# A hybrid layer step on eight cores: the last down projection in four column stretches, its last outputs stored in gathered pieces

## The chip, the cores and the metric

The kernel runs on all 8 cores of one Trainium2 chip, each core with the same program and its own half sequence and sample group. The metric is the device time in microseconds of the slowest core, from the first to the last instruction and what lies around it; the time of a kernel is the median of its runs.

## The reference, cut to what matters

One layer: a mixer, a cross attention and a convolutional feed forward, each with a residual, then a norm over the 2048 channels of every token. The change touches the very end: the last of six groups of the product with `w_d`, the residual add and the final norm.

```python
def rmsnorm(x, g):
    xf = x.astype(jnp.float32)
    y = xf * lax.rsqrt(jnp.mean(xf * xf, axis=-1, keepdims=True) + EPS)
    return (y * g.astype(jnp.float32)).astype(x.dtype)

def conv_ffn(hn, prev, w_g, w_u, c_w, c_b, w_d):
    gc, new_prev = causal_conv(hn @ w_g, prev, c_w)
    return (jax.nn.silu(gc + c_b) * (hn @ w_u)) @ w_d, new_prev
...
    h = h + cross_attn(rmsnorm(h, nx), mk, mv, w_xq, w_xo)
    f, ffn_new = conv_ffn(rmsnorm(h, nf), ffn_prev, w_fg, w_fu, fc_w, fc_b, w_fd)
    return h + f, conv_new, s_new, ffn_new
...
    y_prompt = rmsnorm(hp, norm_final)
    y_sample = rmsnorm(hs, norm_final)
```

## The kernel before, in words

Everything lies channel by channel: a core has 1092 token columns (64 sample tokens, 4 of overlap, 1024 prompt tokens) and 2048 channels as 16 blocks of 128 partitions. `RH` [128, 16, 1092] in float32 is the residual stream, `RB` holds the bf16 activations of the feed forward, and `RA` held its normed input, which nothing reads any more once the last sample weights are done. Each engine's program is written out by hand, with semaphores between engines: `up` counts a step and `at` gives the semaphore and value to wait for. All engines work in order.

The down projection goes in six groups of the 44 blocks of `w_d`'s rows. The first five groups (`pe_d`) make one output block after another over all 1092 columns; VectorE adds each from PSUM to `RH`. The sixth group is `pe_last` (lines 1238 to 1255), and it goes by column stretches instead, so that the final norm of one stretch can run beside the matmuls of the next. `CLAST` (line 41) gives the stretches: columns 0 to 420, 420 to 840 and 840 to 1092. For stretch t and output block dm:

- TensorE makes 8 matmuls into the least recently used of six PSUM banks (`turn6`). The weights are four slabs of four output blocks each, loaded once and read in each stretch. In stretch 0 it waits for each slab at its first block. `pool_slab` (line 2416) issues a slab's load when space for it is free, which for the last slab is when the group before has finished with its own last one.
- VectorE (`dve_last`, line 2387) adds the bank to `RH` in place (`L1778`).
- ScalarE (`act_last`, line 1758) squares the block: blocks 0 and 1 go straight into the accumulators `accf` and `acce`, the others into one of four buffers `sq2`.
- GpSimd (`pool_last`, line 2491) adds the buffers to the two accumulators by turns. In the last stretch it stops after block 11; TensorE sums the last four squares itself.

`pe_total(t)` (line 1222) sums over partitions by multiplying the accumulators with a matrix of ones, in float32, into bank 6 or 7. For a stretch that is not the last it comes after block 3 of the next stretch (`TOTAL_AT`). `act_total(t)` (line 1750) turns the sum into a reciprocal root with Ln and Exp, in the same bank. `dve_y(t, dm)` (line 2381) then scales block dm by that and the gain, in place in `RH` (`L1784`). Where VectorE does so is written in `LAST_Y` (lines 43 and 44): the scalings of stretch 0 behind the adds 5 to 15 of stretch 1; scalings 0 to 9 of stretch 1 behind adds 6 to 15 of stretch 2; then scalings 10 to 15 of stretch 1 and all sixteen of stretch 2 after the last add.

SP stores four scaled blocks at a time (`sp_rest`, line 2569) to `y_all` [2048, 1092] as soon as they are done; in the last stretch the sixteen blocks go in five transfers of 4, 4, 3, 3 and 2 blocks, three from SP and two from ScalarE's queue (line 1774). In `y_all` a row is a channel, so one contiguous piece is one channel's columns of a stretch: 1680 bytes for 420 columns, 1008 for 252. At the very end SP waits for all stores.

The few lines that set the order on VectorE:

```python
        for t, (a, b) in enumerate(CLAST):
            for dm in range(KC):
                dve.wait_ge(*at('l', t, dm))
                ...
                TT(RH[:, dm, a:b], BK[bank['l', t, dm]][:, 0:b - a], RH[:, dm, a:b], ADD)...
                for y in LAST_Y.get((t, dm), []):
                    dve_y(*y)
        for dm in range(10, KC):
            dve_y(1, dm)
        for dm in range(KC):
            dve_y(2, dm)
```

Of the kernel before, what the change touches and what calls it, by code (L numbers as in the profile page):

```python
# [14 lines left out]
KC = 16  # L15
# [22 lines left out]
MEM_AT = list(range(36, 84, 3))  # L38
RSP = [(0, 148, 0, 364), (148, 296, 1, 364), (296, 444, 2, 364), (444, 956, 4, 0), (956, 1092, 3, 364)]
RS_OF = [0, 0, 0, 1, 2]  # L40
CLAST = [(0, 420), (420, 840), (840, 1092)]
TOTAL_AT = 3
LAST_Y = {(1, dm): [(0, y) for y in ys] for dm, ys in zip(range(5, 16), ([0, 1], [2], [3, 4], [5], [6, 7], [8], [9, 10], [11], [12, 13], [14], [15]))}
LAST_Y.update({(2, dm): [(1, dm - 6)] for dm in range(6, 16)})
C3L = [(64, 407), (407, 750), (750, 1092)]
JOIN = 21
DJOIN = 3
# [246 lines left out]
def write_program(plan):  # L294
# [10 lines left out]
    def dout(name, shape):  # L305
        return nc.dram_tensor(name, shape, F32, kind="ExternalOutput").ap()
# [25 lines left out]
    w_fgu = din("w_fgu", [FC, 128, 2 * KC * 128])  # L332
    w_fd = din("w_fd", [22, 128, 4096])

    y_all = dout("y_all", [D, NT])
    o_conv = dout("o_conv", [128, 8 * 34])
    o_gla_p = dout("o_gla_p", [128, 1024])
    o_ffn = dout("o_ffn", [128, FC * 34])
# [138 lines left out]
    ub = place_at("ub", [128, NT], F32, Eo + 8768)  # L477
    sq2 = [place_at("sq2%d" % i, [128, 512], F32, Eo + 2048 * i) for i in range(4)]
    acce = place_at("acce", [128, NT], F32, Eo + 8768)
    asm = place_at("asm", [128, 20, 64], BF16, Eo + 13152)  # L480
    Rz, roff = stack(OFF["accf"], [("gs4", [128, 4, 64], F32), ("cc4", [128, 4, 64], F32), ("ub4", [128, 4, 64], F32)])
    gs4, cc4, ub4 = Rz["gs4"], Rz["cc4"], Rz["ub4"]
# [103 lines left out]
    def done_with(key):  # L586
        used.append(index[key])
        return 'used', index[key]
# [633 lines left out]
    def pe_total(t):  # L1222
        a, b = CLAST[t]
        own = 6 + t % 2
        claim([own], 'rsl', t)
        if t == 2:
            pe.wait_ge(*at('y', 0, KC - 1))
        e = 12 if t == 2 else KC
        pe.wait_ge(*at('accl', t, e - 2))
        mm(BK[own][:, 0:b - a], onesf[:, :], accf[:, a:b], True, False)  # L1230
        pe.wait_ge(*at('accl', t, e - 1))
        i_ = mm(BK[own][:, 0:b - a], onesf[:, :], acce[:, a:b], False, t < 2)
        for dm in range(e, KC):
            pe.wait_ge(*at('sql', t, dm))
            i_ = mm(BK[own][:, 0:b - a], onesf[:, :], sq2[dm % 4][:, 0:b - a], False, dm == KC - 1)
        i_.then_inc(*up('pe_fin', ('rsl', t)))

    def pe_last():
        f0 = FG[-1][0]
        pe.wait_ge(*at('aslot', FC - 1))  # L1240
        for t, (a, b) in enumerate(CLAST):
            n = b - a
            for dm in range(KC):
                key = ('fd', fd_at[-2] + dm // 4)
                w = slab_tile(key)
                j = dm % 4
                bk = turn6('l', t, dm)
                if t == 0 and j == 0:
                    pe.wait_ge(*at('slab', index[key]))
                for k in range(8):  # L1250
                    i_ = mm(bk[:, 0:n], w[:, k, j * 128:(j + 1) * 128], aslot(f0 + k)[:, a:b], k == 0, k == 7)
                i_.then_inc(*up('pe_fin', ('l', t, dm), *([done_with(key)] if t == 2 and j == 3 else [])))
                if dm == TOTAL_AT and t > 0:
                    pe_total(t - 1)
        pe_total(2)


    def act_rstd(tag, bs, chunks, ln_out, rs_out, sem, out):
# [499 lines left out]
    def act_last():  # L1758
        for t, (a, b) in enumerate(CLAST):
            for dm in range(KC):  # L1760
                act.wait_ge(*at('free', 'l', t, dm))
                if dm >= 6 or (t > 0 and 2 <= dm):
                    act.wait_ge(*at('accl', *((t, dm - 4) if dm >= 6 else (t - 1, dm + 8 if dm >= 4 else dm + 12))))
                if dm < 2:
                    act.activation(out=(accf, acce)[dm][:, a:b], in_=RH[:, dm, a:b], func=AF.Square).then_inc(*up('act_fin', ('sql', t, dm)))
                else:
                    act.activation(out=sq2[dm % 4][:, 0:b - a], in_=RH[:, dm, a:b], func=AF.Square).then_inc(*up('act_fin', ('sql', t, dm)))
                if dm == TOTAL_AT + 1 and t > 0:
                    act_total(t - 1)
        act_total(2)  # L1770
        a, b = CLAST[2]
        for d0, d1 in ((4, 8), (11, 14)):
            act.wait_ge(*at('y', 2, d1 - 1))
            act.dma_start(out=y_r[:, d0:d1, a:b], in_=RH[:, d0:d1, a:b]).then_inc(*up('outa', ('y4', 2, d0)))


    def TT(out, a, b, op):
# [603 lines left out]
    def dve_y(t, dm):  # L2381
        a, b = CLAST[t]
        if dm == 0:
            dve.wait_ge(*at('rl', t))
        STT(RH[:, dm, a:b], RH[:, dm, a:b], gains[:, GI['fin'], dm:dm + 1], BK[6 + t % 2][:, 0:b - a], MUL, MUL).then_inc(*up('dve_fin', ('y', t, dm)))

    def dve_last():
        for t, (a, b) in enumerate(CLAST):
            for dm in range(KC):
                dve.wait_ge(*at('l', t, dm))  # L2390
                if t == 0:
                    dve.wait_ge(*at('free', 'd', len(FG) - 2, dm))
                TT(RH[:, dm, a:b], BK[bank['l', t, dm]][:, 0:b - a], RH[:, dm, a:b], ADD).then_inc(*up('dve_fin', ('free', 'l', t, dm)))
                for y in LAST_Y.get((t, dm), []):
                    dve_y(*y)
        for dm in range(10, KC):
            dve_y(1, dm)
        for dm in range(KC):
            dve_y(2, dm)


    next_slab = [0]
# [88 lines left out]
    def pool_last():  # L2491
        for t, (a, b) in enumerate(CLAST):
            for dm in range(KC):
                if 2 <= dm < (12 if t == 2 else KC):
                    acc = (accf, acce)[dm % 2]
                    pool.wait_ge(*at('sql', t, dm))
                    pool.wait_ge(*at('sql', t, dm - 2) if dm < 4 else at('accl', t, dm - 2))
                    pool.tensor_tensor(out=acc[:, a:b], in0=acc[:, a:b], in1=sq2[dm % 4][:, 0:b - a], op=ADD).then_inc(*up('pool_fin', ('accl', t, dm)))
# [64 lines left out]
    def sp_rest():  # L2563
        sp.wait_ge(*at('accf', 15))
        sp.dma_start(out=pcg[:, :, :], in_=cffn_d.rearrange("p (j r) -> p j r", j=FC)).then_inc(*up('pcg', ('pcg',)))
        sp.wait_ge(*at('gtl', FC - 1))
        sp.wait_ge(*at('gtls', len(BATCH) - 1))
        sp.dma_start(out=o_ffn.rearrange("p (j r) -> p j r", j=FC), in_=gtl[:, :, :]).then_inc(*up('out', ('o_ffn',)))
        for t, (a, b) in enumerate(CLAST):
            for d0, d1 in ((0, 4), (4, 8), (8, 12), (12, 16)) if t < 2 else ((0, 4), (8, 11), (14, 16)):  # L2570
                sp.wait_ge(*at('y', t, d1 - 1))
                sp.dma_start(out=y_r[:, d0:d1, a:b], in_=RH[:, d0:d1, a:b]).then_inc(*up('out', ('y4', t, d0)))
        for name in ['out', 'outa', 'ogp', 'ocv', 'mst0', 'mst1', 's0b0', 's0b1', 's0b2', 's0b3']:
            sp.wait_ge(cnt.sem[name], cnt.n[name])

# [166 lines left out]
```

## Time and profile before

| what | us |
|---|---|
| median of 3 runs | 1957.08 |
| lowest and highest run | 1928.41, 1961.92 |
| the profiled execution, its own time | 1925.2 |
| its span on core 6, the slowest | 1924.1 |
| spans of cores 0 to 7 | 1922.6, 1914.8, 1921.5, 1916.2, 1914.7, 1921.3, 1924.1, 1918.4 |
| TensorE busy on core 6 | 1860.4 |

The profile is of one execution. Its times count in microseconds from the first instruction of each core. PE is TensorE, PEld its weight loads, DVE VectorE, ACT ScalarE, POOL GpSimd, SP SyncE; L1784 is line 1784 of the kernel, often that of a helper, so the tiles (out<-in) tell what is meant. A float32 matmul shows as two records. A row of a stretch gives start:end, its length, then for each engine its busy time with the number of instructions (PE, PEld, DVE, ACT, POOL), the granted TensorE clock as a share of full speed, the busy share of the core's 16 DMA engines (above 1 where transfers overlap on an engine), and the GB/s that they moved. A landing is the time from the issue of a transfer to its completion.

### The profile page before, as it was taken

The page shows a single profiled execution, that of the slowest core. Times are in us where ns is not written, and L with a number is a line of the kernel's source. Part 1 is how long each engine was busy: PE and PEld are TensorE (multiplying, and loading weights), DVE is VectorE, ACT ScalarE, POOL GpSimd, SP SyncE. Part 2 cuts the span into 40 slices and gives each one's busy share as a digit, 9 for nine tenths or more (in the row PEclk, how much of TensorE's full clock was granted, in tenths as well). Part 3 has the DMA queues.
Part 4 walks back from the last instruction along what each step waited for, and adds up shares of the span by engine and source line. Part 5 has one row for each costly group of instructions (what it writes and reads, how often), then busy time and mean ns, then how long its engine had stood idle before and what let it go on. Part 6 is the DMA issues. An engine that isn't in the chain of part 4 may idle for free.

```text
span 1924.1 us, 35401 instructions; the slowest of 8 cores (1914.7 to 1924.1 us)
## 1 busy us (share of the span) xinstructions
PE 1860.4 (97%) x14228; PEld 1210.4 (63%) x14252; DVE 898.3 (47%) x1441; ACT 497.1 (26%) x786; POOL 305.4 (16%) x360
## 2 busy tenths in 40 slices
PE   6899999999999999989999999999999999999996
PEld 3566766777766664645666666666666666666654
DVE  4773355556333334447453343434445345544347
ACT  5663332233112332246111101210122012211023
POOL 1000000212100010001212211220122012222133
PEclk9999999999999999999999999999999999999998
DMA  9946598988967499997789889788777778777726
GB/s 245 227 97 132 105 211 214 183 157 151 165 178 159 86 153 155 148 172 135 132 132 151 149 144 162 142 149 153 137 136 134 140 134 153 138 133 144 135 45 187
DMA packets 59919, 288.64 MB, mean 150 GB/s; under 512 B 6464, under 2 KB 13168, under 8 KB 37616
## 3 DMA queue, kind: packets, MB, share of 16 engines
q0 software_dynamic: 37680, 225.67, 68.8%
q1 hardware_dynamic: 18848, 55.61, 9.0%
q10 hardware_dynamic: 3232, 5.10, 0.8%
q8 instruction: 116, 1.90, 0.4%
q14 instruction: 43, 0.35, 0.1%
HBM read 489.06 MB, written 22.96 MB: 266 GB/s over the span
## 4 chain that ended last, share of the span: by engine, by line
PE 87%; DMA 5%; DVE 4%; issue 2%; ACT 1%; POOL 0%; DVEq 0%; ACTq 0%; SPq 0%; POOLq 0%
PE pa L591 48%; PE pb L591 33%; PE pd L591 3%; PE pc L591 3%; DMA s_ws<-w_fgu 2%; DMA s_stg<-x_all 2%; DMA s_ws<-w_xo 1%; DVE s_accf L1778 1%; DVE s_RH L1784 1%; DMA s_ws<-w_fd 1%; DMA s_ws<-w_xm 1%; DVE s_RH L1778 0%; DVE s_acc L1778 0%; DVE s_scr L1812 0%; ACT s_stgp L1333 0%
## 5 line engine op out<-in xcount | busy, mean ns | idle before, releaser
L591 PE MATMUL pa<-s_RA,s_ws 128*128 128x364 bf16 (+3 forms) x3872 | 594.3, 311 | 1.5 <-DMA s_ws<-w_k 1.5
L591 PEld LDWEIGHTS pa<-s_RA,s_ws 128*128 128x128 bf16 x3872 | 364.9, 97 | 204.8 <-issue 4.8
L591 PE MATMUL pb<-s_RA,s_ws 128*128 128x364 bf16 (+3 forms) x2432 | 366.5, 308 | 6.2 <-DMA s_ws<-w_fgu 3.1
L591 PEld LDWEIGHTS pb<-s_RA,s_ws 128*128 128x128 bf16 x2432 | 225.4, 97 | 131.8 <-issue 12.2
L591 PE MATMUL pb<-s_RB,s_ws 128*128 128x364 bf16 (+4 forms) x1440 | 228.1, 314 | 3.9 <-DMA s_ws<-w_fd 1.8
L591 PE MATMUL pa<-s_RB,s_ws 128*128 128x364 bf16 (+4 forms) x1440 | 226.6, 313 | 0.0
L591 PEld LDWEIGHTS pb<-s_RB,s_ws 128*128 128x128 bf16 x1440 | 138.2, 97 | 84.1 <-issue 7.4
L591 PEld LDWEIGHTS pa<-s_RB,s_ws 128*128 128x128 bf16 x1440 | 139.5, 97 | 77.9
L1778 DVE TENSOR_TENSOR s_gs<-pb,s_rstdf 128x686 f32<-128x686 f32 (+1 forms) x65 | 57.0, 903 | 259.3 <-PE pb L591 254.6
L1784 DVE SCALAR_TENSOR_TENSOR s_cc<-s_gs,s_cf,s_cc 128x1026 f32<-128x1026 f32 (+3 forms) x176 | 139.7, 832 | 70.5 <-ACT s_cc L1692 67.4
L1778 DVE TENSOR_TENSOR s_RH<-pb,s_RH 128x686 f32<-128x686 f32 (+5 forms) x114 | 95.1, 852 | 130.0 <-PE pb L591 130.0
L1778 DVE TENSOR_TENSOR s_RH<-pa,s_RH 128x686 f32<-128x686 f32 (+4 forms) x112 | 94.2, 860 | 117.0 <-PE pa L591 116.9
L2487 POOL TENSOR_TENSOR s_RB<-s_ub,s_cc 128x1092 bf16<-128x1092 f32 (+1 forms) x44 | 106.8, 2427 | 35.0 <-DVE s_ub L1778 24.3
L2416 POOL DMA_DIRECT2D s_ws<-w_fgu x65 | 35.4, 545 | 452.0 <-PE pa L591 416.4
L1695 ACT ACTIVATE s_cc<-s_cc 128x1092 f32<-128x1092 f32 (+1 forms) x44 | 47.9, 1088 | 131.8 <-DVE s_cc L1784 131.8
L1778 DVE TENSOR_TENSOR s_ub<-pa,s_rstdf 128x686 f32<-128x686 f32 (+1 forms) x65 | 56.9, 903 | 34.4 <-PE pa L591 34.4
L1778 DVE TENSOR_TENSOR s_t<-pa,s_rstd 128x364 f32<-128x364 f32 x72 | 38.0, 533 | 57.8 <-PE pa L591 55.6
L591 PE MATMUL pa<-s_memTt,s_ws 128*128 128x256 bf16 x512 | 58.5, 273 | 1.5 <-DVE s_t L1778 1.5
L1692 ACT ACTIVATE s_cc<-s_gs,s_cf 128x1092 f32<-128x1092 f32 (+1 forms) x44 | 56.0, 1273 | 8.8 <-DVE s_gs L1781 6.9
L1688 ACT COPY s_gtl<-s_gs 128x2 f32<-128x2 f32 x44 | 8.3, 189 | 186.1 <-DVE s_gs L1778 186.1
L591 PEld LDWEIGHTS pa<-s_memTt,s_ws 128*128 128x128 bf16 x512 | 49.6, 98 | 8.6 <-issue 2.3
L2416 POOL DMA_DIRECT2D s_ws<-w_fd x32 | 17.6, 550 | 216.7 <-PE pa L591 215.5
(389 smaller groups left out, 1818.8 us busy)
## 6 DMA issues: line engine op xcount, KB each, us to landing
s_ws<-w_fgu POOLq DMA_DIRECT2D x65, 1024.0 KB, 10.5
s_ws<-w_fd POOLq DMA_DIRECT2D x32, 1024.0 KB, 10.6
s_ws<-w_xo POOLq DMA_DIRECT2D x16, 1024.0 KB, 15.0
s_ws<-cache_mem_k POOLq DMA_DIRECT2D x16, 1024.0 KB, 12.7
s_ws<-cache_mem_v POOLq DMA_DIRECT2D x16, 1024.0 KB, 12.0
s_ws<-w_conv POOLq DMA_DIRECT2D x24, 512.0 KB, 7.3
s_RH<-x_all SPq DMA_DIRECT2D x16, 546.0 KB, 12.3
s_s0b<-state_gla SPq DMA_DIRECT2D x16, 512.0 KB, 7.9
```

Source lines behind the costliest of these rows:

```text
L591: return pe.matmul(out, lhsT=lhsT, rhs=rhs, start=first, stop=last, skip_group_check=True)
L1688: act.copy(out=gtl[:, fc, 32:34], in_=gs[:, NT - 2:NT]).then_inc(*up('act_ffn', ('gtl', fc)))
L1692: act.activation(out=cc[:, lo:NT], in_=gs[:, lo:NT], func=AF.Identity, scale=fcw[:, 2, fc:fc + 1], bias=fcb[:, fc:fc + 1]).then_inc(*up('a ...
L1695: act.activation(out=cc[:, lo:NT], in_=cc[:, lo:NT], func=AF.Silu).then_inc(*up('act_ffn', ('cc', fc)))
L1778: return dve.tensor_tensor(out=out, in0=a, in1=b, op=op)
L1784: return dve.scalar_tensor_tensor(out=out, in0=a, scalar=s, in1=b, op0=op0, op1=op1)
L2416: pool.dma_start(out=slab_flat(i), in_=slabs[i][1]).then_inc(*up('slab%d' % (i % NSLAB), ('slab', i)))
L2487: pool.tensor_tensor(out=aslot(fc)[:, lo:NT], in0=ub[:, lo:NT], in1=cc[:, lo:NT], op=MUL).then_inc(*up('pool_ffn', ('aslot', fc)))
```

## The change

The last down projection goes in four column stretches of 308, 280, 252 and 252. `LAST_Y` is written by a rule: behind adds 6 to 15 of a stretch stand scalings 0 to 9 of the stretch before, and behind adds 0 to 5 of stretches 2 and 3 stand scalings 10 to 15 of the stretch before that one. Scalings 10 to 15 of the last stretch but one and the sixteen of the last follow the last add, as before. Stretches 0 and 1 are scaled and stored as they were, to `y_all`, which now has 588 columns. Stretches 2 and 3 are scaled into a new tile `yst` [128, 2, 16, 252], which lies where `RA` was, and stored to a new output `y_end` of the same form, so that the 3 or 4 blocks of a transfer touch in each partition on both sides (4032, 3024 or 2016 bytes); the host puts the two outputs together. The third and fourth total use banks 6 and 7 a second time and wait for the last scaling of the stretch that used it.

```diff
-CLAST = [(0, 420), (420, 840), (840, 1092)]
+CLAST = [(0, 308), (308, 588), (588, 840), (840, 1092)]
+LASTT = len(CLAST) - 1
+NY, NE = 588, 252
 TOTAL_AT = 3
-LAST_Y = {(1, dm): [(0, y) for y in ys] for dm, ys in zip(range(5, 16), ([0, 1], [2], [3, 4], [5], [6, 7], [8], [9, 10], [11], [12, 13], [14], [15]))}
-LAST_Y.update({(2, dm): [(1, dm - 6)] for dm in range(6, 16)})
+LAST_Y = {(t, dm): [(t - 1, dm - 6)] if dm >= 6 else [(t - 2, dm + 10)] for t in range(1, LASTT + 1) for dm in range(KC) if dm >= 6 or t >= 2}
...
-    y_all = dout("y_all", [D, NT])
+    y_all = dout("y_all", [D, NY])
+    y_end = dout("y_end", [128, 2, KC, NE])
...
+    yst = place_at("yst", [128, 2, KC, NE], F32, RAo)
...
-        if t == 2:
-            pe.wait_ge(*at('y', 0, KC - 1))
-        e = 12 if t == 2 else KC
+        if t >= 2:
+            pe.wait_ge(*at('y', t - 2, KC - 1))
+        e = 12 if t == LASTT else KC
...
-        act_total(2)
-        a, b = CLAST[2]
+        act_total(LASTT)
         for d0, d1 in ((4, 8), (11, 14)):
-            act.wait_ge(*at('y', 2, d1 - 1))
-            act.dma_start(out=y_r[:, d0:d1, a:b], in_=RH[:, d0:d1, a:b]).then_inc(*up('outa', ('y4', 2, d0)))
+            act.wait_ge(*at('y', LASTT, d1 - 1))
+            act.dma_start(out=y_end[:, 1, d0:d1, :], in_=yst[:, 1, d0:d1, :]).then_inc(*up('outa', ('y4', LASTT, d0)))
...
-        STT(RH[:, dm, a:b], RH[:, dm, a:b], gains[:, GI['fin'], dm:dm + 1], BK[6 + t % 2][:, 0:b - a], MUL, MUL).then_inc(*up('dve_fin', ('y', t, dm)))
+        STT(RH[:, dm, a:b] if t < 2 else yst[:, t - 2, dm, :], RH[:, dm, a:b], gains[:, GI['fin'], dm:dm + 1], BK[6 + t % 2][:, 0:b - a], MUL, MUL).then_inc(*up('dve_fin', ('y', t, dm)))
...
-            dve_y(1, dm)
+            dve_y(LASTT - 1, dm)
         for dm in range(KC):
-            dve_y(2, dm)
+            dve_y(LASTT, dm)
...
-            for d0, d1 in ((0, 4), (4, 8), (8, 12), (12, 16)) if t < 2 else ((0, 4), (8, 11), (14, 16)):
+            for d0, d1 in ((0, 4), (4, 8), (8, 12), (12, 16)) if t < LASTT else ((0, 4), (8, 11), (14, 16)):
                 sp.wait_ge(*at('y', t, d1 - 1))
-                sp.dma_start(out=y_r[:, d0:d1, a:b], in_=RH[:, d0:d1, a:b]).then_inc(*up('out', ('y4', t, d0)))
+                if t < 2:
+                    sp.dma_start(out=y_r[:, d0:d1, a:b], in_=RH[:, d0:d1, a:b]).then_inc(*up('out', ('y4', t, d0)))
+                else:
+                    sp.dma_start(out=y_end[:, t - 2, d0:d1, :], in_=yst[:, t - 2, d0:d1, :]).then_inc(*up('out', ('y4', t, d0)))
```

The remaining lines of the diff only put `LASTT` where the number 2 stood, in `pe_total`, `pe_last` and `pool_last`, and join the outputs on the host.

## Rows read from the trace of the kernel before

**Rows 1.** The page, its first line.

```profile
span 1924.1 us, 35401 instructions; the slowest of 8 cores (1914.7 to 1924.1 us)
```

**Rows 2.** Chain that ended last, from 1842 us on (start us, us, what).

```profile
1842.22 4.26 PE pb L591 x24
...
1870.62 1.41 PE pc L591 x4
...
1889.93 2.58 PE pa L591 x24
1892.51 1.51 PE pd L591 x4
```

**Rows 3.** Timeline, core 6 (start us, us, engine, line, operation).

```profile
1874.87 1.28 ACT L1754 ACT_TABLE_LOAD   x1
...
1905.03 1.86 PE L591 MATMUL pc<-s_sq,s_onesf 128*128 128x252 f32 x8
1905.11 4.02 DVE L1784 SCALAR_TENSOR_TENSOR s_RH<-s_RH,s_cf,pd 128x420 f32<-128x420 f32 x7
...
1907.46 0.39 ACT L1756 ACTIVATE pc<-s_rstdf 128x252 f32<-128x252 f32 x1
1909.05 6.28 DVE L1784 SCALAR_TENSOR_TENSOR s_RH<-s_RH,s_cf,pc 128x252 f32<-128x252 f32 x16
```

**Rows 4.** Output transfers: ScalarE's issues, their landings, then the landings of SP's eleven.

```profile
L1774 ACTq DMA_DIRECT2D y_all<-s_RH x2: 384/388/392, 1912.3 to 1914.6; - x2
...
DMA to landing us min/median/max: 9.0/9.2/9.4
...
DMA to landing us min/median/max: 3.9/5.7/8.7
```

**Rows 5.** Stretches: core 6 (five), core 7 (two), core 0; then core 7's timeline.

```profile
1882.00:1884.00 2.00, 2.00 (x13) 1.11 (x12) 2.00 (x5) 1.06 (x2) 1.45 (x3) 1.00 1.05 337
1908.00:1912.00 4.00, 0.00 (x0) 0.00 (x0) 4.00 (x11) 0.00 (x0) 0.00 (x0) 0.70 1.08 234
1914.00:1916.00 2.00, 0.00 (x0) 0.00 (x0) 1.33 (x4) 0.00 (x0) 0.00 (x0) 0.50 1.08 225
1918.00:1920.00 2.00, 0.00 (x0) 0.00 (x0) 0.00 (x0) 0.00 (x0) 0.00 (x0) 0.50 1.10 329
1922.00:1924.00 2.00, 0.00 (x0) 0.00 (x0) 0.00 (x0) 0.00 (x0) 0.00 (x0) 0.50 0.20 57
...
1908.00:1912.00 4.00, 0.00 (x0) 0.00 (x0) 0.22 (x1) 0.00 (x0) 0.00 (x0) 0.50 1.12 217
1916.00:1918.00 2.00, 0.00 (x0) 0.00 (x0) 0.00 (x0) 0.00 (x0) 0.00 (x0) 0.50 0.08 16
...
1914.00:1916.00 2.00, 0.00 (x0) 0.00 (x0) 1.27 (x4) 0.00 (x0) 0.00 (x0) 0.50 1.08 336
...
1901.94 6.28 DVE L1784 SCALAR_TENSOR_TENSOR s_RH<-s_RH,s_cf,pc 128x252 f32<-128x252 f32 x16
```

**Rows 6.** Weight loads of the last down projection: last issue, landings of six.

```profile
L2416 POOL DMA_DIRECT2D s_ws<-w_fd x1: 527/527/527, 1842.8 to 1842.8; - x1
...
DMA to landing us min/median/max: 7.8/10.5/14.4
```

**Rows 7.** Groups by line and shape, 1842 to 1926 us (busy us, mean ns).

```profile
L2498 POOL TENSOR_TENSOR s_accf<-s_accf,s_sq 128x420 f32<-128x420 f32 x14 | 15.0, 1075 | 15.6 <-ACT s_sq L1767 15.6
L1778 DVE TENSOR_TENSOR s_RH<-pb,s_RH 128x420 f32<-128x420 f32 x17 | 10.1, 592 | 10.3 <-PE pb L591 10.3
...
L1778 DVE TENSOR_TENSOR s_RH<-pa,s_RH 128x252 f32<-128x252 f32 x9 | 3.6, 413 | 0.1
```

**Rows 8.** State stores (sixteen, one), and the packets of SP's queue.

```profile
DMA to landing us min/median/max: 2.7/5.3/11.4
...
o_gla_p<-s_Sst SPq DMA_DIRECT2D x1, 512.0 KB, 7.3
...
q1 hardware_dynamic: 18848, 55.61, 9.0%
```

More of the change, by code:

```diff
@@ L1231, in pe_total @@
         pe.wait_ge(*at('accl', t, e - 1))
-        i_ = mm(BK[own][:, 0:b - a], onesf[:, :], acce[:, a:b], False, t < 2)
+        i_ = mm(BK[own][:, 0:b - a], onesf[:, :], acce[:, a:b], False, t < LASTT)
         for dm in range(e, KC):
@@ L1251, in pe_last @@
                     i_ = mm(bk[:, 0:n], w[:, k, j * 128:(j + 1) * 128], aslot(f0 + k)[:, a:b], k == 0, k == 7)
-                i_.then_inc(*up('pe_fin', ('l', t, dm), *([done_with(key)] if t == 2 and j == 3 else [])))
+                i_.then_inc(*up('pe_fin', ('l', t, dm), *([done_with(key)] if t == LASTT and j == 3 else [])))
                 if dm == TOTAL_AT and t > 0:
                     pe_total(t - 1)
-        pe_total(2)
+        pe_total(LASTT)
     def act_rstd(tag, bs, chunks, ln_out, rs_out, sem, out):
@@ L2493, in pool_last @@
             for dm in range(KC):
-                if 2 <= dm < (12 if t == 2 else KC):
+                if 2 <= dm < (12 if t == LASTT else KC):
                     acc = (accf, acce)[dm % 2]
@@ L2725 @@
         sl = slice(16 * c, 16 * c + 16)
-        y = r["y_all"].T
+        y = np.concatenate([r["y_all"].T, r["y_end"].reshape(128, 2, KC, NE).transpose(1, 3, 2, 0).reshape(2 * NE, D)])
         y_prompt[seq, half * 1024:(half + 1) * 1024] = y[68:NT]
```

## The prediction, made blind

> **What bounds the kernel now.** I read the page first, for the span of 1924.1 us on core 6, the slowest [rows 1]. Nothing ahead of the last down projection is edited, so only what follows it can move. The chain in order of time shows where that stretch starts (1842.2, the first group of 420 columns) and that the TensorE holds the chain with the inner totals among its matmuls until past 1894 [rows 2]. Then I read the timeline of the end [rows 3]: the last norm total leaves the TensorE at 1906.9 and ScalarE has the reciprocal root at 1907.85, but VectorE still scales 420-wide blocks of the stretch before until 1909.13 and starts the last sixteen at 1909.05. They end at 1915.33, 8.8 us before the span's end, and nothing but output transfers is under way after that.
>
> The landings [rows 4] say what these are: ScalarE's last transfer is issued at 1914.6 and lands after 9.0 us, at 1923.6, 0.5 us before the span's end. The best of SP's output transfers, all of which but three carry 840 KB in 1680-byte pieces, lands after 3.9 us. So 9.0 us for 378 KB are a queue, not a latency. The stretches show it: core 6's DMA engines are full (share 1.08) in 1908 to 1912 and in 1914 to 1916 and move 234 and 225 GB/s; from 1918 they move 329 at a share of 1.10 [rows 5]. Its neighbour, core 7, writes 217 GB/s from 1908 to 1912 and next to nothing after 1916, when core 6 speeds up. Core 0 is at 336 already in 1914 to 1916. So two neighbours share about 450 GB/s of writing, one alone gets 330 to 336 with these pieces, and the slowest core's tail is a backlog of writes. (That cores 6 and 7 pair up and their time axes coincide is inferred from these rates.)
>
> **TensorE, first three stretches.** A group of 24 matmuls takes 4.26 us at 420 columns and 2.58 at 252 [rows 2]: 177.5 and 107.5 ns a matmul, or 2.5 ns plus 0.417 ns a column. So 308 columns cost 130.8 and 280 cost 119.2 ns; the stretches take 128 each: 16.75, 15.25, 13.76, 13.76 us. The total columns are the same, and the 128 added matmuls cost 128 x 2.5 ns = 0.3 us. The inner totals took 1.41 and 1.51 for two of 420 [rows 2]; now there are three, of 308, 280 and 252, about 1.03, 0.94 and 0.85, or 0.1 less. Together the TensorE ends 0.2 us later. Weight loads stay under it: the 252-wide stretch ran at 107.5 ns with one load for each matmul already, and the new widths are no smaller.
>
> The clock stays: the granted clock is 1.00, the 2.4 GHz level, while matmuls run [rows 5] (1882 to 1884), and no gap is added between them.
>
> **Weights.** The first stretch is shorter, so its last slab (output blocks 12 to 15) is wanted earlier: at 1842.2 + 12 x 1.047 = 1854.8 instead of 1859.3. It is issued at 1842.8; the six such loads of this end land after 7.8 to 14.4 us [rows 6]. This one has no other load ahead of it, so I take the best, 1850.6. Cover of 4.2 us is left, and I cost it at nothing; after 14.4 us it would stall the TensorE by 2.4.
>
> **VectorE, ScalarE, GpSimd.** Seven scalings of 420 columns take 4.02 us and sixteen of 252 take 6.28 [rows 3], a pitch of 0.56 and 0.39. Adds take 592 ns at 420 columns and 413 at 252 [rows 7]; the overlap of neighbours, 0.08, taken off, their pitch is 0.51 and 0.33. Between these, 308 and 280 give 0.39 and 0.36 for an add and 0.45 and 0.42 for a scaling. Per output block VectorE then has at most 0.36 + 0.45 = 0.81 us against 0.95 of the TensorE in the second stretch, 0.33 + 0.45 = 0.78 and 0.33 + 0.42 = 0.75 against 0.86 in the third and fourth. Today the last stretch has 0.33 + 0.56 = 0.89 against 0.86. GpSimd's adds take 1.07 us at 420 [rows 7], against 1.42 of the TensorE; even if they shrank by half the ratio of the columns only, they would take 0.93 (308), 0.89 (280) and 0.86 (252) against 1.05, 0.95 and 0.86. ScalarE has one square a block and keeps that pace today. The first reciprocal root needs a table load of 1.28 us [rows 3]; VectorE, whose first scaling comes behind its add 6, waits about 1 us there, and adds 7 and on wait behind that; with six banks between it and the TensorE and 0.14 us won per block, it is made good. SP issues four transfers more, each hidden, since it does nothing else. The new wait of the third total is for scaling 15 of the first stretch, done some 12 us before; that of the fourth for scaling 15 of the second, done some 8 us before. Both cost nothing. Above the 0.2 us, then, the 16 added adds, squares and scalings are hidden.
>
> **Start and end of the last scalings.** The total of the last stretch leaves the TensorE at 1907.1, the root is there at 1908.1. VectorE has add 15 and six scalings of 252 instead of 420 behind it: 1905.3 + 6 x 0.39 = 1907.7. It is free first, so ScalarE's root is what is late, and the sixteen scalings run from 1908.15 to 1914.4 (6.28 us, as now). That is 0.9 us earlier. The last issues come at 1913.8 and 1914.5.
>
> **The write queue.** This is the larger term. Today 840 KB, the last quarter of the 420-wide stretch, are issued when its last scaling ends, at 1909.1 [rows 3], and stand ahead of the last 2016 KB. Afterwards it is 504 KB at about 1907.7, and the quarters before it at 1900.4, 1903.8 and 1906.1; each is 0.516 MB, at first one in 3.4 us, 152 GB/s, so even 225 GB/s leaves no queue until 1906. The delays around the bytes: 0.86 MB in 3.9 us are 2.5 us at 340 GB/s and 1.4 without bytes. The last stretch of core 6 moves 57 x 2 = 0.11 MB, so its last byte goes near 1922.4 and is reported landed 1.2 us later, at 1923.6. So 1.2 lie behind the bytes, and 0.2 or somewhat more ahead; I take 0.5.
>
> From 1906.6 core 6 has 0.516 + 0.516 + 2.064 = 3.10 MB left. Core 7 is 7.1 us ahead (its sixteen scalings start at 1901.94 [rows 5] against 1909.05), so it starts its own 3.10 MB at 1899.5; part of the time alone, at a mean of some 260 GB/s, it has 1.26 MB left at 1906.6. Both at 225 give 1912.2 for core 7. Core 6 then has 1.84 MB left; at 335 GB/s its last byte goes at 1917.7. Pieces of 1680 bytes reached 337 at a share of 1.05 [rows 5] (1882 to 1884), pieces of 1008 bytes 329 at 1.10, so larger pieces do a little more per share: 350 seems the least that 4 KB would give at 1.10, and I take it: 1917.5, landed at 1918.7.
>
> For a 4 KB store the trace has only the state rows: 512 KB, 2.7 us at best, 11.4 at worst, and 7.3 for another of 512 KB [rows 8]. That parts which touch on both sides are merged into one piece is shown by the packets of SP's queue: 18848 is what comes out if a state row of four 1 KB parts is one packet [rows 8]. Were the new stores 1008-byte pieces all the same, 335 GB/s would hold, and the end moves by 0.2 us.
>
> The span then ends at 1918.7 + 0.5 = 1919.2, a gain of 4.9 us: 0.9 from VectorE and 4.0 from the queue. The bounds: with today's 8.3 us from the last scaling to the last landing the gain is 0.9; with a last landing 2.7 us after its issue at 1914.5, the least of any 512 KB store, it is 6.4. I stay above the middle, since the shared rate is read from the same transfers at the same place.
>
> The Trainium skill, in "HBM Reference", Specifications, has the two cores of a pair share about 716 GB/s, 358 each when both stream. This trace's pair stays at 234 + 217 = 451 GB/s with its 1.0 to 1.7 KB pieces [rows 5], so for before the trace disagrees, and the measurement decides; for 4 KB pieces no row decides.
>
> **Against the clock of the runs.** The profiled execution took 1925.2 us, 1.1 more than its span [rows 1]; it would become 1920.3. The timed runs are 1928.4, 1957.1 and 1961.9: a spread of 33.5 us lies over a gain below 7. I take the gain off the median: 1957.1 - 4.9 = 1952.2. A difference below 2% (39 us) is about what a measurement of this kernel can't tell from none.
>
> **Rivals.**
> A, the writes stay slow to the end, at 230 GB/s: 3.10 MB take 13.5 us from 1906.6, landed at 1921.3; span 1921.8, gain 2.3, time 1954.8. For it: eight microseconds at 225 to 234. Against: core 6 speeds up when its neighbour ends [rows 5]. 20%.
> B, 4 KB pieces lift the shared limit, and the queue is empty when the last transfer is issued: landing 2.8 us after 1914.5, span 1917.8, gain 6.3, time 1950.8. For it: the best state store, 2.7 us. Against: the pair has moved no more than 451 where both write. 12%. "HBM Reference" of the Trainium skill, by its 358 a core, would have this one.
> C, slower: the new output lies at 32,256 bytes from partition to partition, a run of its own for each, and HBM writes of that form are slow. At the pace of the 7.3 us row ((7.3 - 1.4) us for 0.524 MB, 89 GB/s) the 4.13 MB from 1900.9 on end at 1947.3, landed at 1948.5, span 1949.0, 24.9 us slower, time 1982.0. It decides from 3.10 MB / (1922.4 - 1906.6) = 196 GB/s: below that the kernel is slower than before. For it: the slow state rows. Against: they stood in the middle of the kernel, beside weight loads, and the best one did not suffer. 5%.
> D, the last slab comes as late as 14.4 us after its issue: a stall of 2.4, gain 2.5, time 1954.6. 5%.
> The forecast itself, a gain of 3 to 6 us: 58%.
>
> **Numbers.** Apart from C the gain lies between 0.9 and 6.4 us, but the time is taken from runs that differ by more. The low end is the profiled execution less the best gain, 1918.8, and a little below, 1917; the high end is the slowest run with the least gain, 1961. Only C, 5%, and a run outside those seen lie beyond. Faster by over 2%: 0.03, since only the draw of runs could give it; slower by over 2%: 0.02, C with such a draw; within 2%: 0.95.
>
> **What would show it.** The last stretch's down matmuls end within 0.3 us of before; its first scaling starts at 1908.1 to 1908.3, right behind ScalarE's root, where before it stood behind VectorE's own work; SP's queue has 18656 packets and ScalarE's 2592; the last issue is at 1914.5 and the last landing near 1919, under 5 us from its issue; core 6 is at 225 GB/s and then above 330. It is wrong if the writes stay under 260 GB/s after the neighbour ends, if the TensorE waits for weights near 1855, or if the last scalings start later than 1908.5.

## The result, and the profile after

Timed beside the kernel before, the changed kernel takes 0.9957 of its time, with a 95% interval of 0.9944 to 0.9969: of some 1926 us that is 8.3 us less, between 6.0 and 10.8. Its six runs have a median of 1918.76 us (lowest 1917.40), those of before, now six, 1927.41 (lowest 1923.87). Two of the first three runs of before, 1957.08 and 1961.92, and two of the six of the changed kernel, 2094.91 and 2185.65, belong to slower executions into which both kernels fall now and then and that the comparison leaves out; the median of 1957.08 was not the usual time of before. The profiled execution took 1917.4 us.

The page of the kernel after, its first line, and the packets of SP's and ScalarE's queues:

```profile
span 1916.3 us, 35858 instructions; the slowest of 8 cores (1906.7 to 1916.3 us)
...
q1 hardware_dynamic: 18656, 55.61, 8.9%
q10 hardware_dynamic: 2592, 5.10, 0.8%
```

The span is 7.8 us shorter than in [rows 1], and the packets are the forecast ones, so the gathered stores do merge. Not all of the 7.8 us is the change's. The chain that ended last, from the start of the first stretch (start us, us, what):

```profile
1840.87 3.14 PE pb L594 x24
...
1902.37 0.86 PE pa L594 x8
1903.23 2.57 PE pd L594 x12
```

The stretch begins at 1840.87 here and at 1842.22 in [rows 2], though nothing ahead of it was edited: 1.35 us of the 7.8 are a difference between two executions. In the profiles of the experiments below, where nothing ahead of it was edited either, it begins anywhere from 1841.9 to 1847.1. So I compare the tail, the span less the start of the first stretch: 81.9 us before, 75.4 after, 6.5 less. On the TensorE the down matmuls end 62.36 us after the stretch's start (1903.23); from [rows 2] and [rows 3] it was about 62.1. The end of the timeline, core 6:

```profile
1903.67 2.79 DVE L1786 SCALAR_TENSOR_TENSOR s_yst<-s_RH,s_cf,pc 128x252 f32<-128x252 f32 x7
...
1903.92 1.86 PE L594 MATMUL pd<-s_sq,s_onesf 128*128 128x252 f32 x8
...
1906.35 0.38 ACT L1759 ACTIVATE pd<-s_rstdf 128x252 f32<-128x252 f32 x1
1906.84 6.29 DVE L1786 SCALAR_TENSOR_TENSOR s_yst<-s_RH,s_cf,pd 128x252 f32<-128x252 f32 x16 [0.37 <-ACT pd L1759]
```

VectorE is done with the scalings left over at 1906.46, waits 0.37 us for the root and ends at 1913.13, 72.26 us after the stretch's start against 73.11 before [rows 3]: 0.85 us earlier. Then the stores: ScalarE's two, with their landings, then the landings of SP's seven into `y_end`, and two stretches of core 6 (columns as in [rows 5]):

```profile
L1776 ACTq DMA_DIRECT2D y_end<-s_yst x2: 338/338/338, 1910.1 to 1912.4; - x2
...
DMA to landing us min/median/max: 2.4/2.5/2.7
...
DMA to landing us min/median/max: 2.3/2.6/3.4
...
1910.00:1912.00 2.00, 0.00 (x0) 0.00 (x0) 2.00 (x7) 0.00 (x0) 0.00 (x0) 0.50 0.86 355
1912.00:1914.00 2.00, 0.00 (x0) 0.00 (x0) 1.13 (x3) 0.00 (x0) 0.00 (x0) 0.50 0.95 368
```

[rows 4] had 9.0 to 9.4 us for ScalarE's two; now every one of these nine lands within 3.4 us of its issue, and the DMA engines are no longer full. From the last scaling's end to the span's end it was 8.8 us, now 3.2. That is 5.6 us of the 6.5; the queue is gone, not shortened.

### The profile page after: what moved, and what is told of

The parts are those of the page before. It is cut to its first block, busy times and chain, and to the rows that moved or that the text cites. A ratio compares the mean times of both kernels' runs of the same rounds, so it can differ in the third digit from the quotient of the medians.

```text
span 1916.3 us, 35858 instructions; the slowest of 8 cores (1906.7 to 1916.3 us)
## 1 busy us (share of the span) xinstructions
PE 1859.6 (97%) x14384; PEld 1222.5 (64%) x14384; DVE 904.0 (47%) x1473; ACT 500.7 (26%) x804; POOL 308.6 (16%) x374
## 4 chain that ended last, share of the span: by engine, by line
PE 88%; DMA 5%; DVE 3%; issue 2%; ACT 1%; POOL 0%; DVEq 0%; ACTq 0%; SPq 0%; POOLq 0%
PE pa L594 48%; PE pb L594 34%; PE pc L594 3%; PE pd L594 3%; DMA s_stg<-x_all 2%; DMA s_ws<-w_fgu 1%; DMA s_ws<-w_xo 1%; DMA s_ws<-w_conv 1%; DVE s_acc L1780 1%; DVE s_accf L1780 1%; DMA s_ws<-w_xm 1%; DVE s_RH L1780 0%; DVE s_yst L1786 0%; DVE s_scr L1814 0%; DMA s_pcg<-cache_ffn 0%
## 5 line engine op out<-in xcount | busy, mean ns | idle before, releaser
L594 PEld LDWEIGHTS pb<-s_RB,s_ws 128*128 128x128 bf16 x1512 | 145.2, 97 | 75.6 <-issue 4.8
L594 PEld LDWEIGHTS pa<-s_RB,s_ws 128*128 128x128 bf16 x1496 | 145.0, 97 | 72.3
L1780 DVE TENSOR_TENSOR s_RH<-pb,s_RH 128x686 f32<-128x686 f32 (+6 forms) x123 | 96.7, 802 | 124.2 <-PE pb L594 123.7
L1780 DVE TENSOR_TENSOR s_RH<-pa,s_RH 128x686 f32<-128x686 f32 (+5 forms) x119 | 95.3, 818 | 114.7 <-PE pa L594 114.3
```

The lines of the kernel that those rows point to most:

```text
L594: return pe.matmul(out, lhsT=lhsT, rhs=rhs, start=first, stop=last, skip_group_check=True)
L1780: return dve.tensor_tensor(out=out, in0=a, in1=b, op=op)
```

## The experiments

**What the tables below compare.** "Tail" is the span less the start of the first stretch in one profile of the slowest core; "last two landings" are those of ScalarE's two stores at the end; "timed" is the ratio to the kernel before with its interval. "Ends off 32" counts how many of the two ends of a piece of the last stretch in device memory lie off a multiple of 32 bytes, worked out from the addresses on the assumption that an output begins on such a multiple. An end on such a multiple is called even, one off it uneven. Where rates of two neighbours are added, they are read at the same time of each core's own axis. That the axes coincide is inferred: in before, x3 and x5 the slower core speeds up within about 1.5 us of the time at which the other's writes end; for the other kernels it is taken to hold.

| kernel | tail us | last two landings us | timed | pieces of the last stretch, bytes | ends off 32 |
|---|---|---|---|---|---|
| before | 81.9 | 9.0, 9.4 | 1 | 1008 | 1 |
| the change | 75.4 | 2.4, 2.7 | 0.9957 [0.9944, 0.9969] | 4032, 3024, 2016 | 0, in two stores 1 |
| x1_stretches_only | 80.0 | 6.7, 7.4 | 0.9990 [0.9979, 1.0000] | 1008 | 1 |
| x2_gather_last_only | 77.8 | 4.3, 4.6 | 0.9978 [0.9968, 0.9988] | 4032, 3024, 2016 | 0, in two stores 1 |
| x3_pieces_1008 | 80.1 | 7.2, 7.5 | 0.9983 [0.9973, 0.9993] | 1008 | 1 |
| x4_aligned_before | 83.4 | 10.2, 10.7 | 1.0001 [0.9991, 1.0012] | 1008 | 1 |
| x6_256_pieces_1024 | 76.2 | 3.0, 3.0 | 0.9972 [0.9960, 0.9984] | 1024 | 0 |
| x7_256_gathered | 75.6 | 2.3, 2.6 | 0.9964 [0.9950, 0.9978] | 4096, 3072, 2048 | 0 |
| x8_shorter_last | 74.5 | 2.2, 2.4 | 0.9965 [0.9952, 0.9978] | 3200, 2400, 1600 | 0 |
| x9_pieces_960 | 75.9 | 3.0, 3.0 | not timed | 960 | 0 |
| x10_pieces_992 | 76.1 | 3.0, 3.0 | not timed | 992 | 0 |
| x11_even_ends_before | 77.5 | 3.9, 4.4 | 0.9992 [0.9982, 1.0002] | 1024 | 0 |
| x12_gathered_uneven | 75.5 | 2.4, 2.7 | 0.9962 [0.9949, 0.9975] | 4032, 3024, 2016 | 0 to 2 |
| x13_even_not_gathered | 75.9 | 2.8, 2.9 | 0.9966 [0.9954, 0.9979] | 992 | 0 |
| x14_even_length_odd_start | 92.7 | 19.1, 20.2 | not timed | 1024 | 2 |
| x15_last_212 | 74.4 | 2.2, 2.5 | 0.9961 [0.9947, 0.9975] | 3392, 2544, 1696 | 0, in two stores 1 |

### The change in its two parts

x1 keeps the four stretches and stores them as before:

```diff
-        STT(RH[:, dm, a:b] if t < 2 else yst[:, t - 2, dm, :], RH[:, dm, a:b], ...
+        STT(RH[:, dm, a:b], RH[:, dm, a:b], ...
-                    sp.dma_start(out=y_end[:, t - 2, d0:d1, :], in_=yst[:, t - 2, d0:d1, :])
+                    sp.dma_start(out=y_r[:, d0:d1, a:b], in_=RH[:, d0:d1, a:b])
```

> The four stretches alone; all outputs go as before, in rows of y_all in pieces of 1232, 1120 and 1008 bytes. Backlog theory (the forecast: what counts is how many bytes stand in the queue when the last scaling ends, and the pair's limit of about 450 GB/s holds for any piece): nearly all of the gain stays, the last landing comes 3.5 to 4.5 us after the end of the last scaling (8.3 before, 2.7 with the whole change), 4 to 5.5 us faster than before. Piece theory (the form of the pieces sets the rate, gathered ones are not slowed by the neighbour): the queue stays, the last landing 5 to 8 us after the last scaling, only 1 to 3.5 us faster than before. Both: the last scalings start 0.9 us earlier than before, counted from the start of the first stretch.

x2 keeps the three stretches of before and gathers only the last:

```diff
-        STT(RH[:, dm, a:b], RH[:, dm, a:b], ...
+        STT(RH[:, dm, a:b] if t < 2 else yst[:, dm, :], RH[:, dm, a:b], ...
+                    sp.dma_start(out=y_end[:, d0:d1, :], in_=yst[:, d0:d1, :])
```

> The three stretches of before, but the last one (252 columns) goes through the gathered tile and output, in pieces of 4032, 3024 and 2016 bytes. Backlog theory: the same bytes stand in the queue, so the last landing stays 7 to 8.3 us after the last scaling, under 1 us faster. Piece theory: the 2 MB of the last stretch go at 370 GB/s or more, the last landing 4 to 6 us after the last scaling, 2 to 4 us faster. Both: the last scalings start where they did before.

The stretches alone give 1.9 us (0 to 4.0), the gathering of the last stretch alone 4.2 (2.3 to 6.2). In x1 the last landing still comes about 7 us after the last scaling. The backlog theory, my forecast's, wanted 4 to 5.5 us from the first and under 1 us from the second: it falls on both.

### Size, or where a piece begins and ends

x3 is the whole change with 1024 bytes of room for each 1008-byte block, so that nothing merges; x4 is the kernel before with every stretch at a multiple of 2048 bytes in the output's row:

```diff
-NY, NE = 588, 252
+NY, NE, NQ = 588, 252, 256
-    y_end = dout("y_end", [128, 2, KC, NE])
+    y_end = dout("y_end", [128, 2, KC, NQ])
...
+    out=y_end[:, t - 2, d0:d1, 0:NE], in_=yst[:, t - 2, d0:d1, 0:NE]
```

```diff
-    y_all = dout("y_all", [D, NT])
+    y_all = dout("y_all", [D, 1536])
-    out=y_r[:, d0:d1, a:b]
+    out=y_r[:, d0:d1, 512 * t:512 * t + b - a]
```

> The whole change, but with 256 columns of room for each block of 252 in the gathered tile and output, so that nothing merges: pieces of 1008 bytes, each starting on a 1024-byte boundary of the output. SP's queue has more packets by 128 for each block of the two stretches it stores. If the size of the pieces carries the gain: a queue as in the run with the stretches alone, 1 to 3.5 us faster than before. If it is where the pieces start (aligned or not): as with the whole change, last landing under 3.5 us after the last scaling, 6 to 8 us faster than before. Backlog theory: 4 to 5.5 us faster.

> The kernel before with only the output's row stretched: each column stretch starts at a multiple of 2048 bytes in the output's row; pieces of 1680 and 1008 bytes as before. Start theory (unaligned starts cost the rate): both cores of a pair write at more than 225 GB/s when both write, and the last landing comes 3 to 5 us after the last scaling, 3 to 5 us faster. Size theory and backlog theory: as before, 7 to 8.5 us after the last scaling, within 1 us of before.

An even start alone brings nothing: x3 is where x1 is, with 1024-byte slots and a gathered tile, and x4 is where before is. Core 6 and core 7 of x3 in the same 2 us, then core 6's two landings:

```profile
1912.00:1914.00 2.00, 0.00 (x0) 0.00 (x0) 2.00 (x7) 0.00 (x0) 0.00 (x0) 0.80 1.12 181
...
1912.00:1914.00 2.00, 0.00 (x0) 0.00 (x0) 0.00 (x0) 0.00 (x0) 0.00 (x0) 0.50 1.14 172
...
DMA to landing us min/median/max: 7.2/7.3/7.5
```

The pair writes 353 GB/s with full DMA engines, less than the 451 of [rows 5], where the DMA records show 1680-byte pieces on core 6 and, as here, 1008-byte pieces on core 7. After this I held the size of the pieces for the cause. x6 was the test: 256 columns instead of 252, and 1536 bytes of room in the output, so as many pieces, of 1024 bytes; x7 is its control with merged pieces.

```diff
-CLAST = [(0, 308), (308, 588), (588, 840), (840, 1092)]
+CLAST = [(0, 308), (308, 580), (580, 836), (836, 1092)]
-NY, NE = 588, 252
+NY, NE = 580, 256
-    y_end = dout("y_end", [128, 2, KC, NE])
+    y_end = dout("y_end", [128, 2, KC, 384])
...
+    out=y_end[:, t - 2, d0:d1, 0:NE]
```

> Stretches of 308, 272, 256 and 256; the last two gathered in the tile, but with 1536 bytes of room for each block's 1024 in the output, so pieces of exactly 1024 bytes at starts that are multiples of 512. If a piece costs what it does by its size: as the run with 1008-byte pieces, 165 to 185 GB/s for each core where both write, 5 to 7.5 us from last scaling to last landing, 2 to 4 us faster than before. If what hurts is the uneven end of a piece (1008 is not a multiple of 512) : like the whole change, landing under 3.5 us after the last scaling, 7 to 9 us faster.

> The control of the run before: stretches of 308, 272, 256 and 256, the last two gathered in pieces of 4096, 3072 and 2048 bytes. Both theories: like the whole change, 7 to 9 us faster than before, last landing 2.3 to 3.2 us after the last scaling; sixteen scalings of 256 take 0.1 us more.

Sixteen bytes more in each piece, and the queue is gone; ScalarE's two stores of x6:

```profile
DMA to landing us min/median/max: 3.0/3.0/3.0
```

So it isn't the size. In which unit must a piece end? x9 and x10 are x3 with stretches of 240 and 248 columns at the end, 960 bytes (15 x 64) and 992 (31 x 32, no multiple of 64):

```diff
-CLAST = [(0, 308), (308, 588), (588, 840), (840, 1092)]
+CLAST = [(0, 320), (320, 612), (612, 852), (852, 1092)]
-NY, NE, NQ = 588, 252, 256
+NY, NE, NQ = 612, 240, 256
```

(x10: 308, 596, 844 and NE = 248.)

> As the run with 1008-byte pieces (each at a multiple of 1024), but stretches of 320, 292, 240 and 240, so pieces of 960 bytes: 15 times 64, 30 times 32, no multiple of 512. The run with 1008 was slow where both cores wrote (landings 5.3 to 7.8 us on core 6, 166 to 190 GB/s a core), the one with 1024 was not (2.9 to 3.3). If the end must fall on a multiple of 64 or 32: landings 2.8 to 3.5, no stretch under 200 GB/s at a share above 1. If it must be 512: as with 1008, landings of 5 to 8 us. If the size counts: slower than 1008.

> The same with stretches of 308, 288, 248 and 248: pieces of 992 bytes, 31 times 32 but 15.5 times 64. If the unit is 32 bytes: landings 2.8 to 3.5 us. If it is 64: as with 1008, landings of 5 to 8 us and under 200 GB/s where both cores of a pair write.

Both land in 3.0 us. 992 is fast, 1008 is slow: the unit is 32 bytes. x14 is x6 with each piece moved by 16 bytes in the output, so that its length is even and both its ends are off:

```diff
-    out=y_end[:, t - 2, d0:d1, 0:NE]
+    out=y_end[:, t - 2, d0:d1, 4:4 + NE]
```

> The run with 1024-byte pieces, every piece moved by 16 bytes in the output (starts at 16 more than a multiple of 512), so both its start and its end lie off a multiple of 32. If what costs is a 32-byte unit written in part (at either end): slow again, landings of 5 to 8 us and under 200 GB/s where both cores write. If only the length must be a multiple of 32: landings 2.9 to 3.5 us.

It is the slowest of all, and far more than I had expected: 10.8 us of tail more than before. Cores 3 and 2 in the same 2 us, and core 3's two landings:

```profile
1912.00:1914.00 2.00, 0.00 (x0) 0.00 (x0) 2.00 (x7) 0.00 (x0) 0.00 (x0) 0.68 1.22 118
...
1912.00:1914.00 2.00, 0.00 (x0) 0.00 (x0) 0.00 (x0) 0.00 (x0) 0.00 (x0) 0.50 1.15 117
...
DMA to landing us min/median/max: 19.1/19.7/20.2
```

### What a pair can write

x5 issues every gathered store twice, the second time to an output of its own, to have both cores of a pair write at once (it does more work than the reference asks):

```diff
                     sp.dma_start(out=y_end[:, t - 2, d0:d1, :], in_=yst[:, t - 2, d0:d1, :])
+                    sp.dma_start(out=y_dup[:, t - 2, d0:d1, :], in_=yst[:, t - 2, d0:d1, :])
```

> The whole change, and each gathered store of the last two stretches is issued a second time, to an output of its own (work added, so its time is not to be compared). With twice the bytes both cores of a pair must write at once, in 4032-byte pieces. Limit for any piece (the forecast's 451 GB/s for a pair): 225 to 230 GB/s for each core while both write. A cost for each piece: the runs with 1008 and 1680 bytes gave a pair about 345 and 451 GB/s, 2.92 and 3.73 ns for a piece, so 1.7 ns a piece and 1.2 ns for 1000 bytes; 4032 bytes would take 6.6 ns, a pair some 615 GB/s, 300 to 310 each. No limit at all: 370 to 400 each.

Cores 6 and 7, each in two stretches:

```profile
1908.00:1910.00 2.00, 2.00 (x11) 1.73 (x10) 2.00 (x6) 0.42 (x2) 0.00 (x0) 1.00 1.02 417
...
1912.00:1914.00 2.00, 0.00 (x0) 0.00 (x0) 2.00 (x6) 0.00 (x0) 0.00 (x0) 0.77 1.05 323
...
1908.00:1910.00 2.00, 0.00 (x0) 0.00 (x0) 0.50 (x2) 0.00 (x0) 0.00 (x0) 0.50 1.03 407
...
1912.00:1914.00 2.00, 0.00 (x0) 0.00 (x0) 0.00 (x0) 0.00 (x0) 0.00 (x0) 0.50 1.03 313
```

The forecast would have 451 GB/s for the pair. It moves 824 in 1908 to 1910, when by the DMA records both cores write pieces of 4032 bytes, all with even ends, and 636 in 1912 to 1914, when core 7 writes 187 pieces of 3024 bytes with one uneven end and 15 of 4032. So 636 is not the pace of even pieces. Whether the pair would have held 824 for longer with even pieces alone isn't shown. I had expected 615 from a fixed cost for each piece, but that rested on size alone; x6 took its ground away, and 636 came near it for another reason.

What an uneven end costs can be estimated from the time that a pair takes for a piece. x3, one end: 1008 bytes at 353 GB/s are 2.9 ns. x14, both ends: 1024 bytes at 235 are 4.4 ns. At 824 such a piece would take 1.2 ns. So each end costs the pair about 1.5 to 1.6 ns. Before, in 1908 to 1912, core 6 wrote 556 pieces of 1680 bytes and core 7 859 of 1008. That is 2.8 ns for a piece of 1272 bytes in the mean, where 824 would take 1.5, so 1.3 ns for one end. The same working on x5's second stretch gives 2.4 ns, so this is a rough size and no constant.

x12 puts ends off 32 under the gathered pieces: 16 bytes of room ahead in every partition's run.

```diff
-    y_end = dout("y_end", [128, 2, KC, NE])
+    y_end_d = dout("y_end", [128, 2 * KC * NE + 4])
+    y_end = y_end_d[:, 4:4 + 2 * KC * NE].rearrange("p (t k n) -> p t k n", t=2, k=KC)
```

> The whole change, but every gathered piece starts 16 bytes further in the output (four columns of room ahead of each partition's run of 32256 bytes), so pieces of 4032, 3024 and 2016 bytes with uneven starts and ends. If the gain of the gathering is the even ends alone: the queue is back where both write, landings of 5 us and more, under 5 us faster than before. If an uneven end costs a fixed amount a piece: four times fewer pieces, so landings 2.3 to 4 us and 6.5 to 9 us faster, like the whole change.

It is as fast as the change. (A run is then 32272 bytes, so by the addresses half of the 4032-byte pieces have both ends off and half none, which the expectation didn't say.) By the estimate above such a piece takes 4.9 + 1.6 = 6.5 ns in the mean, 620 GB/s for a pair, and cores 6 and 7 of x12 together never move more than 522 in a stretch of 2 us. The gathering, then, helps in two ways, each of which is enough: most of its pieces end evenly, and there are four times fewer to pay for.

### Even ends without gathering

x11 is x4 with 420, 416 and 256 columns; x13 is x1 with 308, 288, 248 and 248 columns, each stretch at a multiple of 1280 bytes. Neither gathers.

```diff
-CLAST = [(0, 420), (420, 840), (840, 1092)]
+CLAST = [(0, 420), (420, 836), (836, 1092)]
```

```diff
+CLAST = [(0, 308), (308, 596), (596, 844), (844, 1092)]
+    y_all = dout("y_all", [D, 1280])
+    out=y_r[:, d0:d1, 320 * t:320 * t + b - a]
```

> The three stretches of before, nothing gathered, each stretch at a multiple of 2048 bytes in the output's row as in the aligned run, but 420, 416 and 256 wide: pieces of 1680, 1664 and 1024 bytes, so the ones of the last two stretches end on a multiple of 64 (the aligned run with 420, 420, 252 was as slow as before). Even-end theory: the queue goes, landings at the end 3 to 4.5 us, the last one 3 to 4.5 us after the last scaling, 3.5 to 5.5 us faster than before with no fourth stretch and no gathering. Size theory: within 1 us of before.

> Four stretches of 308, 288, 248 and 248 in the residual tile itself, as in the run with the stretches alone, but each stretch at a multiple of 1280 bytes in the output's row: pieces of 1232 (no multiple of 32), 1152, 992 and 992 bytes (multiples of 32). Even-end theory: no queue, the last landing 2.9 to 3.5 us after the last scaling, span less the start of the first stretch 75.5 to 76.5 us (before 81.9, the whole change 75.4, the stretches alone 80.0), and 5 to 8 us faster in timed runs. If the gain needs the gathering: 78 us or more, and under 4 us faster.

Core 0 and core 1 of x11 in the same 2 us:

```profile
1906.00:1908.00 2.00, 0.00 (x0) 0.00 (x0) 1.90 (x5) 0.00 (x0) 0.00 (x0) 0.50 1.02 338
...
1906.00:1908.00 2.00, 1.90 (x9) 1.33 (x7) 2.00 (x5) 0.42 (x2) 0.00 (x0) 1.00 1.00 383
```

By the DMA records core 0 writes pieces of 1024 bytes here and core 1 pieces of 1664, all even. The pair moves 721 GB/s, where in [rows 5] a pair moved 451 with pieces of 1008 and 1680 bytes and one uneven end in each.

x13 has nearly all of the gain, with neither the gathered tile nor the second output: 6.6 us (4.1 to 8.9) and a tail of 75.9. x11 has the short landings, and a tail 4.4 us below before and 5.9 below x4, which has its layout with uneven ends, but was timed only 1.5 us faster (-0.4 to 3.5), less than the 3.5 to 5.5 expected. Its profiled execution, 1921.65, is one of the fastest of the nine compared, which go from 1920.84 to 1927.83. Its profile and its runs disagree, and I can't say why; x13 shows that even ends are worth their gain in timed runs, x11 leaves open how much they are with three stretches.

### A shorter last stretch

With the queue gone the width of the last stretch sets the end. x8 makes the stretches 308, 300, 284 and 200, x15 308, 308, 264 and 212:

```diff
-CLAST = [(0, 308), (308, 588), (588, 840), (840, 1092)]
+CLAST = [(0, 308), (308, 608), (608, 892), (892, 1092)]
```

> Stretches of 308, 300, 284 and 200, the last two gathered in pieces of 4544 and 3200 bytes. With no queue left, what follows the last column is set by the width of the last stretch: sixteen scalings take 0.83 us less (52 ns each), the total 0.5 less, the root 0.1 less, in all 1.3 to 1.5 us faster than the whole change, the last landing still under 3 us after the last scaling. Rival: at 200 columns a block takes the TensorE 0.69 us and VectorE 0.70 (add and a scaling of 284), so VectorE falls behind or its six scalings left over end after the root, and 0.5 us or less is gained.

> Stretches of 308, 308, 264 and 212, gathered as with 284 and 200. A block of the last stretch takes the TensorE 0.73 us and VectorE 0.70, so VectorE keeps up and the last scalings start with the root, not behind the six left over. Sixteen scalings take 0.65 us less than with the whole change, the total 0.40, the root 0.08: span less the start of the first stretch 74.2 to 74.6 us (whole change 75.4, 284 and 200: 74.5), so 1 us faster than the whole change, 7 to 10 faster than before. Rival: VectorE is late again, or the queue comes back: 75 us or more.

The root and the last scalings of x8 on core 6:

```profile
1910.43 0.34 ACT L1759 ACTIVATE pd<-s_rstdf 128x200 f32<-128x200 f32 x1
1911.38 5.41 DVE L1786 SCALAR_TENSOR_TENSOR s_yst<-s_RH,s_cf,pd 128x200 f32<-128x200 f32 x16
```

In x8 the root is there at 1910.77 and VectorE comes at 1911.38: it is 0.6 us late, as the rival had it. In x15 it comes 0.14 us behind the root (1910.12 against 1909.98). The tails are 0.9 and 1.0 us below the change's; for x8 that lies between the 1.3 to 1.5 expected and the rival's 0.5. Timed, neither can be told from the change (0.9965 and 0.9961 against 0.9957, each with an interval of more than a tenth of a per cent on either side), so no version here is shown to beat it.

## Why the prediction was right or wrong

**The TensorE, the weights, the hidden work: right.** The down matmuls end 0.2 to 0.3 us later in the stretch than before, as forecast. The last slab is issued at 1841.4 and lands after 8.1 us, and the chain runs on without a gap over the place where it is wanted. VectorE waits 1.0 us for the first root, forecast about 1, and the chain stays on the TensorE to the last down matmul. Rival D didn't happen.

**The last scalings: right.** 0.85 us earlier in the stretch against 0.9, right behind the root instead of behind VectorE's own work.

**The write queue: the step that failed.** I predicted 4.0 us from it and a last landing 4.3 us after the last scaling's end; it gave 5.6 and 2.4 (the last is issued at 1913.2 and takes 2.3). The working rested on one premise, that two neighbours share about 450 GB/s whatever they write, and on another, that 1008-byte pieces would end only 0.2 us later than gathered ones. Both are refuted: pairs with even pieces move 721 (x11) and 824 GB/s (x5), and x3, the change with 1008-byte pieces, has 4.7 us more tail than the change. The 350 GB/s that I took for a core alone was low too: with 4032-byte pieces core 6 of x5 moves 403 in 1918 to 1920. What the trace of before held was a limit on pieces with one uneven end. The rows could not show that, since all its last pieces have exactly one such end; but the share of the DMA engines above 1 with a third less moved [rows 5] said that each piece took longer, and I read it as bytes. And the same trace has a stretch that 450 doesn't fit: in 1902 to 1904 core 6 moved 305 GB/s and core 7 301, both with 1680-byte pieces, 393 and 366 in the first half microsecond and 245 and 265 in the last. So "no more than 451 where both write", my reason against rival B, was not so.

**Rival B** is what happened in time (gain 6.3, against 6.5 in the tail), and I had given it 12%. Its reason, the large pieces, is half of it: even ends do as well. "HBM Reference" of the Trainium skill, Specifications, has about 716 GB/s for the pair. Measured, for 2 us each, were 721 (x11) and 824 (x5) with even pieces, where before had 451. **Rival A** fell (the DMA engines are not full), and so did **rival C**: the stores with a run for each partition are the fastest of all, 2.3 us.

**The numbers.** For the profile the forecast was 1920.3 against 1917.4. The single time was wrong by another step, "I take the gain off the median": 1952.2, against a median of 1918.8. The profiled execution had already shown 1925.2, and a median drawn from two of three runs at 1957 or more was not a base to take a gain of 5 us from. The range held the time only because it reached from the one to the other. The gain itself was to lie between 0.9 and 6.4 us; the tail shrank by 6.5, and the timed runs by 8.3 (6.0 to 10.8), so even the best case allowed for the queue, 5.5 us, came out a little low against 5.6.

## What to carry to other kernels

When the same transfers move a third less while a neighbour writes, look at where their pieces begin and end before calling it a limit of bytes: with both ends on multiples of 32 bytes the same queue vanished here. Choose the columns of a stretch and the row of the output for that first (8 columns of float32), and gather only if there is another reason. And measure an edit of the end from a mark in the trace just ahead of it, since the unedited part differed by up to 6 us between profiles.

## What the runs showed of the hardware

- Storing to device memory at the same time, two neighbours moved 353 GB/s with 1008-byte pieces that have one end off a multiple of 32 bytes (x3), 235 with 1024-byte pieces that have both ends off (x14), 721 with even pieces of 1024 and 1664 bytes (x11) and 824 with even ones of 4032 (x5), each in 2 us. ScalarE's last two stores of 960, 992 and 1024-byte pieces with even ends landed in 3.0 us, those of 1008 in 7.2 and 7.5.
- The Trainium skill, "DMA: Bandwidth & Descriptors", Specifications, puts the least size for full rate at 512 bytes, with a read, a change and a write back below that. Pieces of 1008 and 1680 bytes, well above it, were slowed here by a part of 16 bytes at one end. Whether such a write back is what happens at that end no run tells.
- Alone, a core moved 1008-byte pieces with one uneven end at 329 GB/s before [rows 5] and at 369 in x3 (core 6, 1918 to 1920), and even ones of 1024 bytes at 344 in x6 (core 1, the same time), so most of the cost shows only when the neighbour writes too.
- x4, with even starts, stretches at multiples of 2048 bytes and one uneven end in each piece, had slower last landings (10.2 to 10.7 us) than before (9.0 to 9.4), though before has one such end in each piece too; that is open.
